# Hybrid decoder layer on eight cores: six wide projections of the prompt's section put one or two small stages earlier

**Profiler page.** The page is one execution under the profiler, slowest core; times in us unless marked ns, Lnnn a source line. Parts: engine busy times, 40 slices in busy tenths (PEclk is TensorE's granted clock), DMA queues, the critical chain, the costliest instruction groups (busy, mean ns, idle before and its releaser), DMA issues.

```text
span 1292.5 us, 38862 instructions; the slowest of 8 cores (1267.4 to 1292.5 us)
## 1 busy us (share of the span) xinstructions
PE 1073.6 (83%) x16232; PEld 883.5 (68%) x16232; DVE 917.7 (71%) x1949; ACT 744.1 (58%) x1577; POOL 215.4 (17%) x319
## 2 busy tenths in 40 slices
PE   7795355885781798899999999999989989998975
PEld 7795243654540577678778778778878878877855
DVE  0010334553543689989999999999999999989864
ACT  1000102332222888888887887877977978857642
POOL 0001021455400003112112102112102111211200
PEclk9976776675776898899999999999999999998988
DMA  8998962898653664356577577477567557647665
GB/s 226 218 227 153 122 186 37 100 134 143 165 163 126 202 192 146 116 166 213 157 252 237 148 241 227 146 255 222 163 220 245 179 168 260 193 131 235 175 195 173
DMA packets 134699, 234.50 MB, mean 181 GB/s; under 512 B 42954, under 2 KB 44235, under 8 KB 133964
## 3 DMA queue, kind: packets, MB, share of 16 engines
q1 hardware_dynamic: 130624, 210.68, 53.0%
q0 software_dynamic: 1152, 18.12, 11.5%
q10 hardware_dynamic: 2748, 3.21, 1.0%
HBM read 236.37 MB, written 31.85 MB: 208 GB/s over the span
## 4 chain that ended last, share of the span: by engine, by line
PE 52%; DMA 16%; ACT 12%; DVE 12%; issue 5%; SPq 3%; POOL 1%; DVEq 0%; ACTq 0%; POOLq 0%
PE pv L171 35%; PE pa L171 16%; DMA sb_stg<-wblk 3%; DMA sb_wr<-wblk 3%; DMA sb_HsR<-S 3%; DMA sb_hTf<-conv 2%; DMA sb_wf<-w_ada 2%; ACT L157 1%; ACT sb_junk L157 1%; DMA wblk<-wblk_in 1%; SPq L1699 1%; DMA sb_Hs_in<-C 1%; ACT sb_NN L157 1%; ACT sb_pv L157 1%; ACT sb_Wp L157 1%
## 5 line engine op out<-in xcount | busy, mean ns | idle before, releaser
L171 PE MATMUL pv<-sb_hTp,sb_wr 128*128 128x256 bf16 x1984 | 239.6, 276 | 8.3 <-ACT sb_acc L157 3.5
L171 PEld LDWEIGHTS pv<-sb_hTp,sb_wr 128*128 128x128 bf16 x1984 | 192.0, 99 | 41.3 <-issue 6.8
L171 PE MATMUL pa<-sb_hTp,sb_wr 128*128 128x256 bf16 x1152 | 139.6, 276 | 5.0 <-ACT sb_Wp L157 1.4
L171 PEld LDWEIGHTS pa<-sb_hTp,sb_wr 128*128 128x128 bf16 x1152 | 109.9, 99 | 24.4 <-ACT sb_NN L157 2.5
L142 DVE SCALAR_TENSOR_TENSOR sb_acc<-sb_QKr,sb_pconv,sb_acc 128x256 f32<-128x256 f32 x192 | 104.7, 611 | 0.0
L171 PE MATMUL pv<-sb_sT,sb_wf 128*128 128x17 f32 x384 | 79.4, 366 | 7.7 <-DMA sb_wf<-w_ada 7.2
L171 PEld LDWEIGHTS pv<-sb_sT,sb_wf 128*128 128x128 f32 x384 | 79.2, 322 | 8.0 <-DMA sb_wf<-w_ada 7.4
L157 ACT ACT_TABLE_LOAD x60 | 77.0, 1283 | 2.5 <-PEq L3261 1.1
L157 ACT ACTIVATE sb_NN<-pa 128x512 bf16<-128x512 f32 (+1 forms) x110 | 58.6, 547 | 3.5 <-PE pa L171 3.5
L136 POOL TENSOR_TENSOR sb_Hm<-sb_Ht,sb_pLt 128x260 f32<-128x260 f32 x32 | 25.3, 791 | 209.1 <-DVE sb_Hp L136 209.1
L171 PE MATMUL pv<-sb_wr,sb_mg 128*128 128x256 bf16 x512 | 58.3, 273 | 1.6 <-DVE sb_mg L136 1.6
(11 more groups left out here) (567 smaller groups left out, 2833.1 us busy)
## 6 DMA issues: line engine op xcount, KB each, us to landing
sb_wr<-wblk SPq DMA_DIRECT2D x272, 512.0 KB, 4.7
wblk<-wblk_in POOLq DMA_DIRECT2D x34, 512.0 KB, 14.5
sb_stg<-wblk SPq DMA_DIRECT2D x34, 512.0 KB, 9.0
sb_wf<-w_ada SPq DMA_DIRECT2D x24, 512.0 KB, 9.7
sb_xh<-xall SPq DMA_DIRECT2D x16, 512.0 KB, 5.6
sb_xp<-xall SPq DMA_DIRECT2D x16, 512.0 KB, 4.4
y<-sb_xp SPq DMA_DIRECT2D x16, 512.0 KB, 3.6
sb_HsR<-S SPq DMA_DIRECT2D x8, 256.0 KB, 8.1
```

The costliest lines, as they stand in the source:

```text
L171: return self.carry(self.h.matmul(out, **kw))
```

**Old kernel.**

- median of 3 runs: 1293.38 us (1289.44 to 1294.27)
- the profiled execution: its own time, its span: 1293.53 us, 1292.5 us
- spans of the cores: 1267.4 to 1292.5 us
- TensorE matmul busy: 1073.6 us (83%)
- VectorE busy: 917.7 us (71%)
- ScalarE busy: 744.1 us (58%)
- GpSimd busy: 215.4 us (17%)
- chain that ended last: PE 52%, DMA 16%, ACT 12%, DVE 12%

**Reference program.**

```python
h = rmsnorm(x, g_norm) * (1.0 + ada_scale[:, None]) + ada_shift[:, None]
p = h @ w_in
p_shift, z_a, qk_pre, v_b, o_b, i_b, f_b, z_b, gl_a, gl_b = split_cols(p, IN_SIZES)
ps = p_shift + mu_shift * (prev - p_shift)
r, k, v, wl, al = split_cols(ps, SHIFT_SIZES)
y_a, S_T = rwkv7_mix(r, k, v, wl, al, S0, ...)       # S = S*d - (S kk)(kk a)^T + v k^T ; y = S r
out_a = y_a * jax.nn.silu(z_a)
qk = jax.nn.silu(conv_b + sum(buf[:, j:j + T] * conv_w[j] for j in range(CONV_W)))
hb, C_T, n_T, m_T = mlstm_chunkwise(q_b, k_b, v_b, i_pre, logf, C0, n0, m0)
out_b = jax.nn.sigmoid(o_b) * head_rmsnorm(hb, gn_w) * jax.nn.silu(z_b)
merged = jax.nn.sigmoid(gl_a) * (out_a @ w_up_a) + jax.nn.sigmoid(gl_b) * (out_b @ w_up_b)
x = x + ada_gate[:, None] * (merged @ w_out)
return rmsnorm(x, g_final)
```

**Change tried.** Only the order of the list changes. Six entries move ahead of one or two others, and no entry is added or removed: `wl:1` ahead of `A:0:1`; `qk:0:1` ahead of `mS:-1:1` and `cm:0:0`; `rkv:1:0:0` ahead of `H:-1`, `Hb:-1`, `m5:-1:0`, `m6:-1:0`, `fin:-2`, `L:0:3` and `cm:0:1` (of these only `H` and `L` have TensorE work); `rkv:1:0:1` ahead of `var:-1:0`; `zb:0:1` ahead of `var:-1:1`; `qk:0:3` ahead of `L:3:1`. As every engine walks the list, the parts of ScalarE, VectorE and GpSimd move too. The order in which wide stages follow each other, and so that of the weight loads, is the same.

```diff
--- before.py
+++ after.py
@@ -1806,16 +1806,17 @@
 
 CHUNKED = ("A", "L", "T", "W", "U", "H", "Y", "T0", "Hb")
 SECTION = """
-mE:-1:1:0 Y:-2 T:-1:6 og:0:0 zb:0:0 zg:0:0 head:1:1 head:1:0 head:1:3 W:-1 A:0:0 T0:0 A:0:4 A:1:0 T0:1 A:1:2 A:0:2 mf:-1:0 A:0:1 wl:1 L:0:1 L:1:1
-mS:-1:1 cm:0:0 qk:0:1 bon:0:1 T:0:2 L:0:2 T:1:2 L:1:2 og:0:1 L:1:3 ct:0:1 m4:-1:0 U:-1 T:1:3 out:-2:0 T:0:3 A:0:3 out:-2:1 mb:-1:0
-H:-1 Hb:-1 m5:-1:0 m6:-1:0 fin:-2 L:0:3 cm:0:1 rkv:1:0:0 A:1:1 T:1:4 md:-1:1 mn:-1:1 Y:-1 T:0:4 sqy:-1:0 L:1:4 mf:-1:1 m4:-1:1 ii:0 ij:0 ik:0 il:0 sqy:-1:1
-L:0:4 var:-1:0 rkv:1:0:1 mu:-1:1 mb:-1:1 T:0:5 W:0 L:1:5 m5:-1:1 m6:-1:1 L:0:5 var:-1:1 zb:0:1 zg:0:1 sg:1:0 qk:0:2 A:2:2 T:1:5 T:0:6 ix:0 A:2:0 T0:2
-pre1:1:0 sc:1:0 post2:-1:0 oA:-1:0 gl:-1:0:0 sq:1:0 za:0:0 post2:-1:1 oA:-1:1 A:1:4 U:0 T:1:6 A:3:0 T0:3 L:2:1 gl:-1:0:1 rkv:1:0:2 kk:1:0 ct:0:2 gl:-1:1:1
-gl:-1:1:0 up:-1:0 mg:-1:0 H:0 Hb:0 A:2:1 ig:0 ih:0 im:0 in:0 id:0 A:1:3 za:0:1 cm:0:2 up:-1:1 mg:-1:1 L:3:1 qk:0:3 ip:0 if2:0 L:3:2 mc:0:0 L:2:2 tk:1:0 T:2:2 W:1 v:0
-L:2:3 mE:0:0:1 Y:0 ct:0:3 T:2:3 L:2:4 U:1 T:3:2 A:2:3 A:3:2 gl:-1:2:1 cm:0:3 pre2:1:0 ep:1:0 pre3:1:0 gl:-1:2:0 mw:0:0 norm:2
-T:2:4 L:2:5 qk:1:0 rkv:1:1:1 rkv:1:1:2 rkv:1:1:0 Y:1 H:1 Hb:1 A:2:4 L:3:3 sq:1:1 bon:1:0 T:3:3 if:1 up:-1:2 mg:-1:2 mE:0:0:0 kk:1:1 L:3:4 W:2
-T:2:5 T:3:4 mk:0:0 sg:1:1 ct:1:0 pre1:1:1 sc:1:1 tk:1:1 gl:-1:3:1 mS:0:0 gl:-1:3:0 head:2:2 T:2:6 ep:1:1 A:3:3 A:3:4 T:3:5 mn:0:0 mu:0:0
-mc:0:1 U:2 mk:0:1 up:-1:3 mg:-1:3 pre2:1:1 L:3:5 A:3:1 H:2 Hb:2 pre3:1:1 md:0:0 mw:0:1 mE:0:1:1
+mE:-1:1:0 Y:-2 T:-1:6 og:0:0 zb:0:0 zg:0:0 head:1:1 head:1:0 head:1:3 W:-1 A:0:0 T0:0 A:0:4 A:1:0 T0:1 A:1:2 A:0:2 mf:-1:0 wl:1 A:0:1 L:0:1
+L:1:1 qk:0:1 mS:-1:1 cm:0:0 bon:0:1 T:0:2 L:0:2 T:1:2 L:1:2 og:0:1 L:1:3 ct:0:1 m4:-1:0 U:-1 T:1:3 out:-2:0 T:0:3 A:0:3 out:-2:1 mb:-1:0
+rkv:1:0:0 H:-1 Hb:-1 m5:-1:0 m6:-1:0 fin:-2 L:0:3 cm:0:1 A:1:1 T:1:4 md:-1:1 mn:-1:1 Y:-1 T:0:4 sqy:-1:0 L:1:4 mf:-1:1 m4:-1:1 ii:0 ij:0
+ik:0 il:0 sqy:-1:1 L:0:4 rkv:1:0:1 var:-1:0 mu:-1:1 mb:-1:1 T:0:5 W:0 L:1:5 m5:-1:1 m6:-1:1 L:0:5 zb:0:1 var:-1:1 zg:0:1 sg:1:0 qk:0:2 A:2:2
+T:1:5 T:0:6 ix:0 A:2:0 T0:2 pre1:1:0 sc:1:0 post2:-1:0 oA:-1:0 gl:-1:0:0 sq:1:0 za:0:0 post2:-1:1 oA:-1:1 A:1:4 U:0 T:1:6 A:3:0 T0:3 L:2:1
+gl:-1:0:1 rkv:1:0:2 kk:1:0 ct:0:2 gl:-1:1:1 gl:-1:1:0 up:-1:0 mg:-1:0 H:0 Hb:0 A:2:1 ig:0 ih:0 im:0 in:0 id:0 A:1:3 za:0:1 cm:0:2 up:-1:1
+mg:-1:1 qk:0:3 L:3:1 ip:0 if2:0 L:3:2 mc:0:0 L:2:2 tk:1:0 T:2:2 W:1 v:0 L:2:3 mE:0:0:1 Y:0 ct:0:3 T:2:3 L:2:4 U:1 T:3:2 A:2:3 A:3:2
+gl:-1:2:1 cm:0:3 pre2:1:0 ep:1:0 pre3:1:0 gl:-1:2:0 mw:0:0 norm:2 T:2:4 L:2:5 qk:1:0 rkv:1:1:1 rkv:1:1:2 rkv:1:1:0 Y:1 H:1 Hb:1 A:2:4 L:3:3
+sq:1:1 bon:1:0 T:3:3 if:1 up:-1:2 mg:-1:2 mE:0:0:0 kk:1:1 L:3:4 W:2 T:2:5 T:3:4 mk:0:0 sg:1:1 ct:1:0 pre1:1:1 sc:1:1 tk:1:1 gl:-1:3:1 mS:0:0
+gl:-1:3:0 head:2:2 T:2:6 ep:1:1 A:3:3 A:3:4 T:3:5 mn:0:0 mu:0:0 mc:0:1 U:2 mk:0:1 up:-1:3 mg:-1:3 pre2:1:1 L:3:5 A:3:1 H:2 Hb:2 pre3:1:1
+md:0:0 mw:0:1 mE:0:1:1
 """.split()
 
 
```

**Estimate beforehand.** TensorE was taken as the bound. Terms of 4.1 us less 0.24 gave near 3.9 us a section, 27 us over about seven; slack returning a third left about +20 us: 1313 us, 80% range 1290 to 1333.

**Effect.** Run time went up by 7.5%.

The change makes the kernel slower: 1389.48 us (1386.31 to 1394.14) against 1293.12 us (the median of before with a fourth execution added), a ratio of 1.0748 (1.0721 to 1.0776), +96 us.

The account below looks back on a forecast made before the run.

Parts of the forecast that it names:

- What bounds the kernel: Sections are bound by TensorE, busy 96.22 of 100 us; what stalls it or shortens its stages moves the end.
- The first projection of the next section's rkv: At the output projection, ScalarE sits until rkv's matmuls end; `fin` starts 2.7 us later, counted as 2 us a section.
- The moves "counted as nothing": All moves besides `rkv:1:0:0`, `wl:1` with `qk:0:1`, and `qk:0:3`: no ScalarE delay counted.
- the `m5` term: `m5` (1.29 us) and `fin` run only after rkv's copies, delaying the `sb_NN` copy: 2 us a section.
- the fourth `qk` projection: Copy of `L:3:1` falls behind those of `qk`, and `L:3:2` waits for it: 1 us a section.
- `wl` and the second `qk` projection: Tanh of `wl`, waiting 1.10 us for VectorE, precedes the copy that frees the bank for `qk`: 1.1 us a section.
- the slack and the saving: Two deductions: slack elsewhere gives back a third of 27 us; two contacts of wide stages save 0.24 us a section.
- Slack gives back a third: Slack elsewhere returns, by estimate, a third of the 27 us over seven sections, leaving about +20 us.
- The rival, that ScalarE catches up before TensorE needs it,: Earlier rkv and `sqn` sums close waits of some 2 us around 756 us: near 1284 us; chance of faster 0.13.
- The saving of 0.24 us a section: Wide stages touch at rkv behind the output projection and `qk:0:3` behind `up`: 2 us saved in all.

Follow-up runs that it names:

- the four parts: Kernel before with, in order, only `rkv:1:0:0`, only `zb:0:1`, `wl:1` with `qk:0:1`, or `rkv:1:0:1` with `qk:0:3` moved on all engines: 1320.96, 1315.47, 1306.21, 1316.85 us.

**Why the prediction had the direction right and the size wrong.**

**The main cause of the +96 us (1293.12 to 1389.48 us, ratio 1.0748) is ScalarE's list, which the moves reorder together with TensorE's.** ScalarE works in order: where a moved wide stage's results aren't ready, or its function needs another table, all that stands behind it is late, and TensorE, which was busy 97.80 of 101.79 us of a section, waits. TensorE's waits for ScalarE grew from 3.0 to 13.4 us a section. The second part of the loss is slower matmuls, 4.2 us a section at a granted clock of 0.93 in place of 0.98, of which the moves made one or two at a time show little. The entries seem to jump one or two small stages, and on TensorE they do; on ScalarE the first `rkv` projection jumps `m5` and `fin` as well. Wide stages side by side were worth at most 0.12 us a contact (three in a row took 5.40 us, one alone 1.92), at two places.

**What bounds the kernel.** The prediction put the bound at TensorE in the prompt's sections. Right as far as the runs go: a section grew by 15.8 us, of which 11.6 are idle time of TensorE and 4.2 longer matmuls, and where one move alone added 4.1 us of waiting a section, about 29 us over seven sections, the kernel took 25 us longer.

**The first projection of the next section's rkv.** The prediction said that ScalarE would sit until its matmuls end and do the functions of `m5` (a logarithm and an exponential) and the squares of `fin` only then, 2.7 us late, and counted 2 us a section, as the projection's own copies no longer stand behind. The mechanism is right, the term too small: TensorE's wait for the copy of `sb_NN` grew from 1.11 to 5.21 us, 4.1 us. With this move alone the kernel took 1320.96 us (ratio 1.0190). The prediction's own 2.7 us and the table load of 1.28 us ahead of `m5`, which moved too and which it left out, come to 4.0 us. Taking 0.7 us off was wrong: before the change the copy of `sb_NN` ran at 755.49 us, ahead of the projection's copies at 755.97 us, so there was nothing to take off. With `m5` alone put ahead of the projection again, and TensorE's order the same, the kernel took 1306.96 us (ratio 1.0085), and the wait was 2.60 us: table load and functions, 2.6 us, are more than half of this move's cost.

**The moves "counted as nothing".** The prediction put two of the moves, `zb` and the second `rkv` projection, at nothing without a reason. This is the step that failed; the `m5` term above and the missing clock term below failed beside it. The prediction priced only the place of a stage on TensorE and the length of ScalarE's copies, and did not ask which table the moved function needs, nor what ScalarE waits for in a stage that was jumped.
- `zb` (a tanh) moved between two `var` stages (logarithm and exponential): table loads rose from 60 to 74, and TensorE waited 2.78 us more at the next wide stage. With this move alone the kernel took 1315.47 us (ratio 1.0160), a fifth of the whole. The Trainium skill, *ScalarE: Activation LUTs*, section "Table sets: the hidden batching unit", says to batch activation calls by set, and lists the logarithm with the exponential in one set; by that rule a tanh put between two such pairs would cost loads. The trace agrees, with three loads of 1.28 us where one stood.
- The second `rkv` projection ahead of `var`: ScalarE's next square waits until TensorE has run `var`, and the copy of `sb_NN` behind it is late by 1.05 us for TensorE. With this move and that of the fourth `qk` projection alone the kernel took 1316.85 us (ratio 1.0175); no run separates the two, whose waits are 1.05 and 1.15 us.

**The moves that were priced at about their size.** For `wl` and the second `qk` projection the prediction said 1.1 us: the wait for the copy of `sb_Kt` that frees the bank is 1.91 us, and a wait of 0.62 us behind it is gone, 1.3 us net. The two alone took 1306.21 us (ratio 1.0101), about 13 us by the ratio, where the waits come to 9 us over seven sections; the interval of the ratio runs from 7 to 20 us. For the fourth `qk` projection, 1 us was said and 1.15 us was seen.

**What the miss is made of.** By the runs, about 77 us were missed: 21 for `zb`, 16 for the second `rkv` with the fourth `qk` projection (23 measured, 7 counted), 11 for the first `rkv` projection (25 against 14), 5 for `wl` with the second `qk` (13 against 8), some 9 for the slack and the saving that were taken off, and 16 that show only with all moves together.

**Slack gives back a third.** Little or nothing came back: the first `rkv` projection's 29 us of waits cost 25 us, the `zb` move's 2.78 us a section, 19 us over seven, cost 21. VectorE was busy 97.02 of 101.79 us and TensorE 97.80. In the full change the clock fell as well: the granted clock of a section went from 0.98 to 0.93, and the wide stage right behind the 2.78 us stall took 3.60 us in place of 1.92. The sum had no term for these 4.2 us a section, which over seven sections would be 29 us.

**The rival, that ScalarE catches up before TensorE needs it,** did not happen: TensorE's longest wait of the section went up from 1.11 to 5.21 us.

**The saving of 0.24 us a section.** Not seen: at the output projection the next wide stage waited 0.88 us for its weights. In all, TensorE's waits for weights did not grow (from 560 to 1160 us they are 2.4 to 5.5 us on the eight cores after, 3.2 to 6.1 us before), so this one may have stood elsewhere before; no run settles it. At the other contact nothing waited and the wide stage took 1.91 us; if a tenth of a us was saved, no run shows it in the time.

**A rival explanation: TensorE's new order itself.** Two runs bear on it. With ScalarE's `m5` moved and TensorE's order untouched, over half of one move's cost came back. With four of the moves made on TensorE alone, and the other engines in the old order, the kernel took 1303.46 us (ratio 1.0079): less than with `zb` alone moved on all engines (1.0160) or the first `rkv` projection (1.0190), but not nothing. The largest wait added there, 1.05 us, goes with ScalarE waiting 1.61 us, against 0.45 before, on a small TensorE stage that had been jumped. So TensorE's order matters where another engine's list holds a wait on it.

**What stays open.** The parts that were run alone sum to 6.3% against 7.5%. What differs is the clock: from 560 to 1160 us the granted clock was 0.97, 0.98, 0.99 and 0.99 in the four parts (the slowest core of each), 0.98 before and 0.93 with all moves. So most of the drop belongs to the moves together, and no run shows which of them it needs. That stalls close together hold the clock down longer would fit, but was not tested.

**What to carry to other kernels.**

Where all engines walk one list of stages, a move on the busiest engine is a move on each of the others: read for each engine what stands just behind the new place and what it will wait for there. On ScalarE, write the table of each function beside the list, since one tanh put between two logarithms costs two loads of 1.28 us. If the aim is TensorE's order alone, move it on TensorE alone, and check whose list waits on the stage that was jumped: here four such moves still cost 0.8%, and gained nothing. Don't add up stalls measured one at a time and expect the clock to stay: all together it was lower than in any part.

**What the runs showed of the hardware.**

- A table load in a busy stream cost 1.31 us from one function's end to the next one's start (802.97 to 804.28 us in the kernel after), little more than the load's own 1283 ns.
- After a stall of 2.78 us, a whole stage ran at the lower of TensorE's two clocks (1.2 of 2.4 GHz): the granted clock was 0.50, the 16 matmuls of 128x128 by 128x256 took 3.60 us against 1.92, and 419 ns each in the mean against 273 ns. Other stages behind stalls ran in part at it (2.52 us at a granted clock of 0.73, 3.04 us at 0.60 with `zb` alone moved). The Trainium skill, *TensorE: Matmul & The Clock Gate*, section "What's actually happening", says that activity releases a throttle whose default is half speed; the granted clock of 0.50 behind the stall agrees with that.

The stretch behind the 2.78 us stall, with columns as in the windows above:

```profile
805.02:808.60 3.58, 3.58 (x18) 2.31 (x20) 1.29 (x2) 3.46 (x6) 0.00 (x0) 0.50 0.00 0
```
